# Weight and activation sums of a seven-product FFN, moved from GpSimd to VectorE

## The chip, the cores and the metric

The kernel runs on one core of one Trainium2 chip. The metric is the device time of one execution, in microseconds (us); of several runs the median counts. The engines are TensorE (PE, with PEld for its weight loads), VectorE (DVE), ScalarE (ACT), GpSimd (POOL) and SyncE (SP), which issues most transfers.

## The reference

Two blocks are applied one after the other to x, 256 tokens by 1024 channels in float32. The first has two layers, each of them FFN, mixer, FFN:

```
def _swiglu(x, w_gate, w_up, w_down):
    return (jax.nn.silu(x @ w_gate) * (x @ w_up)) @ w_down
...
    for l in range(DEPTH):
        x = x + 0.5 * _swiglu(_rms_norm(x, norm_ffn1[l]), ffn1_w_gate[l], ffn1_w_up[l], ffn1_w_down[l])
...
        x = x + mix @ w_out[l]
        x = x + 0.5 * _swiglu(_rms_norm(x, norm_ffn2[l]), ffn2_w_gate[l], ffn2_w_up[l], ffn2_w_down[l])
```

The mixer joins an RWKV scan, attention and a convolution. The second block is a hybrid layer with attention, convolution, pooling and another kind of FFN. The change concerns the four FFNs of the first block (inner width 2816), here called FFN 1 to 4 in order of time.

## The kernel before

Every float32 matrix is split into a high part (a cast to fp32r, by ScalarE) and a low part (matrix minus high part, by VectorE), and a product is three products: high by high, low by high, high by low. So each weight tile goes through: a transfer into one of six slots (`gate0`, `up0`, `down0`, `gate1`, `up1`, `down1`, 128x2048 float32, 1 MB), ScalarE's cast, VectorE's subtraction, TensorE's products. The parts live in four staging pairs (gate, up, down, extra); three of them are a ring (`RING`) that the seven products of a step use in turn, the fourth holds tiles of `w_down`.

An FFN has 11 groups of 256 inner columns. The first group is computed plainly. The other ten are five steps (`for s in range(1, SUPER + 1)`), each a pair of groups: gate and up weights of 512 columns, cut into two halves of the 1024 rows. The four quarters are G0 in slot `gate0`, G1 in `up0`, U0 in `gate1`, U1 in `up1`. For both token tiles, gate and up together take eight quarter products; the kernel makes them from seven, P1 to P7, with sums of quarters on the weight side and sums of x on the other. The weight sums of a step are: T1 = G0 + U0 (into the tile `mix`), T2 = T1 + U1 (over `gate0`), T3 = U0 + U1 (over `gate1`), T4 = T2 + G1 (over `up0`). P1 and P2 use G0 and G1 as they are, P3 uses U1, P5 uses T1, P6 T2, P7 T3, P4 T4. The activation sums, once per FFN, are four whole quarters of x (high plus low part, `xg`) and four differences of them that depend on each other; ScalarE and VectorE split these too (`high_x`, L1020; `low_x`, L1127).

The order is written out by hand for each engine, and every engine works through its list strictly in that order:

- TensorE in step s: P1, P2 and a tile of `down` (s = 1) or turn, tile, P2 (s > 1); P6; P5; a tile (1 < s < 5); P7; P3; P4; turn. P6, P5 and P3 write to the bank of P1, so each waits until ScalarE has copied the bank out (`copy`, L1026).
- ScalarE: cast of P6, cast of P5, a tile's cast, cast of P7, silu of the gate (`silu_of`, L1030), copy of P6's result, cast of P3, copy of P5's result, cast of P4, a tile's cast, casts of the next P1 and P2. Weight casts are L1011, tile casts L504.
- VectorE: the gate addition `gate_1` of the step before (L1136), `low_ff` (L1166), `product_of` (L1161), low part of P2, `low_ff`, T3 (`sum_3`, L1152), low parts of P6 and P5 (L1119), a tile's low part (L509), `gate_0` (L1136), low parts of P7, P3, P4, a tile's, `up_1` (L1136), low part of the next P1, a product.
- GpSimd (`pool_layer_ffn`): T1 (L1254), T2 (L1260) and T4 (L1263) of each step, and the activation sums (L1270, L1276): in FFN 1 ahead of the first T1, in the others behind it.
- SyncE: once T4 is made (`t_sum` at 3s), the loads of the next pair, each when its slot's low part is done.

The cast of P7 waits for T3, here by this line of ScalarE's `high_of`:

```
                elif i == P7:
                    act.wait_ge(S["c_added"], 4 * s - 3 + 20 * f + past["c_added"])
```

Of the kernel before, what the change touches and what calls it, by code (L numbers as in the profile page):

```python
# [22 lines left out]
P = 128  # L23
# [33 lines left out]
SUMS = {P5: 1, P6: 2, P4: 3}  # L57
# [82 lines left out]
def chain_plan():  # L140
# [32 lines left out]
    "head_sum": 4, "head_root": 4, "head_inv": 2, "head_rows": 2, "head_spread": 4, "keys_ready": 2, "cl_stat": 2,  # L173
# [3 lines left out]
    "x_sums": 16, "a_high": 8, "a_low": 8, "t_sum": 30, "t_high": 30, "t_split": 30, "p_copied": 30,  # L177
    "c_added": 40, "ff_turned": 20,
# [9 lines left out]
    "cend_ready": 1, "y_mm": 2, "y_sq": 2, "y_gated": 2, "gn_rows": 2,   # L188
# [8 lines left out]
def build(nc, a, out):  # L197
    packed_cols = constants()[1]
    ctx = ExitStack()
    with ctx:  # L200
        def sb(name, shape):
# [473 lines left out]
        def pe_layer_ffn(pe, uses, f, n_norm, front=False, order=HALVES, turns=None):  # L675
# [321 lines left out]
        def act_layer_ffn(act, uses, f):  # L997
            kinds = [FIRST_KINDS[n] for n in ("gate0", "up0")]

            def high_of(s, i):  # L1000
# [27 lines left out]
            def silu_of(s, t):  # L1028
                act.wait_ge(S["c_added"], 4 * s - 2 + 2 * t + 20 * f + past["c_added"])
# [79 lines left out]
        def dve_layer_ffn(dve, uses, f, link):  # L1109
# [38 lines left out]

            def sum_3(s):
                dve.wait_ge(S["t_sum"], 3 * s - 2 + 15 * f + past["t_sum"])  # L1150
                dve.wait_ge(loaded["up1"], uses.now("up1", s - 1) * 16)
                dve.tensor_tensor(slot["gate1"][:, :], slot["gate1"][:, :], slot["up1"][:, :], ALU.add)\  # L1152
                   .then_inc(S["c_added"], 1)

            def product_of(s, t):
# [3 lines left out]
                else:  # L1159
                    dve.wait_ge(S["c_added"], 4 * s - 1 + 20 * f + past["c_added"])  # L1160
# [20 lines left out]
            low_of(1, P1)  # L1181
            sum_half(1, 0)
# [14 lines left out]
            for s in range(1, SUPER + 1):  # L1197
# [6 lines left out]
                sum_3(s)  # L1204
# [26 lines left out]

        def pool_layer_ffn(pool, uses, f, n_norm, front=False):
# [45 lines left out]
            if front:  # L1278
                x_sums()
# [2027 lines left out]
```

## Time and profile before

| what | value |
|---|---|
| median of 3 runs (lowest, highest) | 1645.56 us (1644.0, 1645.57) |
| the profiled execution's own time | 1640.43 us |
| its span | 1638.5 us |
| mean granted TensorE clock | 0.938 |
| busy share PE / DVE / ACT / POOL | 85% / 79% / 53% / 31% |

The span runs from the first to the last instruction. A busy share is an average over stages that have different limits. In rows of the timeline the first number is the start, the second the length, in us from the span's start; the bracket gives the engine's idle time before the instruction and what ended it. The granted clock is 1.00 at 2.4 GHz and 0.50 at 1.2 GHz.

### The profile page before, as it was taken

What the parts mean: (1) busy time and instruction counts of PE and PEld (TensorE: products, weight loads), DVE (VectorE), ACT (ScalarE), POOL (GpSimd) and SP (SyncE); (2) the same over time, 40 slices, a digit from 0 to 9 for tenths busy, and PEclk for the clock granted to TensorE, in tenths of its full rate; (3) what the DMA queues carried; (4) which work ended last, traced back from release to release, by engine and by line L of the source; (5) the groups of instructions that cost most, each with busy time, mean ns of one, the idle gap of its engine ahead of it and who ended that gap; (6) DMA issues with size and microseconds to landing.
All of it is one profiled execution on the core that took longest, in us unless ns stands there. A gap on an engine that the chain in (4) does not pass through costs nothing.

```text
span 1638.5 us, 22438 instructions
## 1 busy us (share of the span) xinstructions
PE 1391.6 (85%) x8981; PEld 1152.4 (70%) x8981; DVE 1295.6 (79%) x1228; ACT 861.1 (53%) x1066; POOL 511.4 (31%) x250
## 2 busy tenths in 40 slices
PE   6788889999758888767888999994788799999997
PEld 5566668987546666645666898783566689878886
DVE  5988876667788888688878776679888867599877
ACT  5455556565544555544555665553455545466554
POOL 8333310086353332253332004907333303300000
PEclk8899999999879999978999999996998999999999
DMA  7444436121444443434442722122444377346541
GB/s 277 154 154 154 154 108 200 46 80 53 154 139 147 154 156 118 154 109 168 154 153 83 225 96 79 41 73 106 172 153 153 131 228 236 104 159 209 197 137 68
DMA packets 129539, 230.79 MB, mean 141 GB/s; under 512 B 4687, under 2 KB 69895, under 8 KB 129189
## 3 DMA queue, kind: packets, MB, share of 16 engines
q1 hardware_dynamic: 126960, 223.75, 40.3%
q10 hardware_dynamic: 1877, 5.59, 0.9%
q8 instruction: 67, 1.10, 0.3%
q0 software_dynamic: 608, 0.12, 0.0%
q14 instruction: 27, 0.22, 0.0%
HBM read 228.39 MB, written 2.63 MB: 141 GB/s over the span
## 4 chain that ended last, share of the span: by engine, by line
PE 49%; DVE 28%; ACT 7%; issue 7%; DMA 5%; POOL 4%; ACTq 0%; POOLq 0%; SPq 0%; DVEq 0%
PE bank L524 33%; DVE w_gate L1152 6%; PE bank L911 4%; DVE down_lo L1119 4%; DVE up_lo L509 3%; DMA w_up<-in_ffn_w_gate_dram 3%; DVE gate_lo L1119 3%; DVE extra_lo L1119 3%; PE bank L915 2%; PE bank L1957 2%; DVE work L1161 2%; DMA w_gate<-in_ffn_w_up_dram 1%; POOL xg L1270 1%; POOL xg L1276 1%; ACT extra_hi L1011 1%
## 5 line engine op out<-in xcount | busy, mean ns | idle before, releaser
L1254 POOL TENSOR_TENSOR mix<-w_gate 128x2048 f32<-128x2048 f32 x20 | 100.9, 5043 | 403.6 <-DMA w_gate<-in_ffn_w_up_dram 403.6
L524 PE MATMUL bank<-down_hi,hT 128*128 128x512 f32 (+1 forms) x352 | 137.9, 453 | 66.4 <-DVE down_lo L1119 36.7
L524 PEld LDWEIGHTS bank<-down_hi,hT 128*128 128x128 f32 x352 | 77.5, 221 | 90.7 <-issue 42.9
L524 PE MATMUL bank<-extra_hi,hT 128*128 128x512 f32 x256 | 96.4, 440 | 41.1 <-DVE work L1136 24.3
L524 PE MATMUL bank<-up_hi,ff_hi 128*128 128x512 f32 x288 | 118.9, 413 | 13.0 <-DVE up_lo L509 13.0
L1260 POOL TENSOR_TENSOR w_gate<-mix,w_up 128x2048 f32<-128x2048 f32 x20 | 93.3, 4663 | 99.4 <-DVE down_lo L1119 44.8
L1152 DVE TENSOR_TENSOR w_gate<-w_gate,w_up 128x2048 f32<-128x2048 f32 x20 | 122.8, 6138 | 0.0
L524 PE MATMUL bank<-up_lo,ff_hi 128*128 128x512 f32 x288 | 115.5, 401 | 0.0
L524 PE MATMUL bank<-up_hi,ff_lo 128*128 128x512 f32 x288 | 115.2, 400 | 0.0
L509 DVE TENSOR_TENSOR up_lo<-w_down,up_hi 128x2048 fp32r<-128x2048 f32 x36 | 100.4, 2789 | 11.6 <-ACT up_hi L504 11.6
L1263 POOL TENSOR_TENSOR w_up<-w_gate,w_up 128x2048 f32<-128x2048 f32 x20 | 93.4, 4670 | 48.6 <-DVE gate_lo L1119 22.6
L504 ACT ACTIVATE up_hi<-w_down 128x2048 fp32r<-128x2048 f32 x36 | 68.9, 1915 | 59.1 <-PE bank L524 59.1
L524 PEld LDWEIGHTS bank<-extra_hi,hT 128*128 128x128 f32 x256 | 53.3, 208 | 60.6 <-DVE work L1136 27.2
L509 DVE TENSOR_TENSOR up_lo<-w_up,up_hi 128x2048 fp32r<-128x2048 f32 (+1 forms) x32 | 74.2, 2317 | 17.7 <-ACT up_hi L504 17.7
L524 PE MATMUL bank<-gate_hi,hT 128*128 128x512 f32 x208 | 73.8, 418 | 15.0 <-ACT work L1026 11.1
L1026 ACT ACTIVATE work<-bank 128x512 f32<-128x512 f32 x60 | 35.5, 592 | 86.7 <-PE bank L524 86.7
L524 PE MATMUL bank<-gate_hi,x_hi 128*128 128x512 f32 x96 | 42.0, 437 | 42.9 <-DVE gate_lo L1119 42.9
L2525 POOL TENSOR_TENSOR proj<-proj 128x512 f32<-128x512 f32 x2 | 2.5, 1274 | 240.4 <-ACT proj L2198 240.4
L524 PE MATMUL bank<-down_lo,hT 128*128 128x512 f32 (+1 forms) x176 | 77.2, 438 | 0.0
L1119 DVE TENSOR_TENSOR down_lo<-w_up,down_hi 128x2048 fp32r<-128x2048 f32 x20 | 63.1, 3153 | 16.0 <-ACT down_hi L1011 16.0
L524 PEld LDWEIGHTS bank<-up_hi,ff_hi 128*128 128x128 f32 x288 | 56.8, 197 | 26.1 <-DVE up_lo L509 14.7
L1119 DVE TENSOR_TENSOR extra_lo<-w_up,extra_hi 128x2048 fp32r<-128x2048 f32 x20 | 56.5, 2824 | 22.5 <-ACT extra_hi L1011 22.5
(460 smaller groups left out, 4316.4 us busy)
## 6 DMA issues: line engine op xcount, KB each, us to landing
w_down<-in_ffn_w_down_dram SPq DMA_DIRECT2D x44, 1024.0 KB, 5.4
w_up<-in_ffn_w_up_dram SPq DMA_DIRECT2D x24, 1024.0 KB, 5.3
w_gate<-in_ffn_w_gate_dram SPq DMA_DIRECT2D x23, 1024.0 KB, 5.1
w_gate<-in_ffn_w_up_dram SPq DMA_DIRECT2D x20, 1024.0 KB, 5.8
w_up<-in_ffn_w_gate_dram SPq DMA_DIRECT2D x20, 1024.0 KB, 5.2
w_up<-in_w_in_dram SPq DMA_DIRECT2D x12, 1024.0 KB, 9.1
w_gate<-in_w_up_dram SPq DMA_DIRECT2D x11, 1024.0 KB, 5.0
w_up<-in_w_up_dram SPq DMA_DIRECT2D x11, 1024.0 KB, 5.1
```

The lines of the kernel that those rows point to most:

```text
L504: act.activation(staged[kind][0][:, 0:cols], slot[sl][:, 0:cols], ACT.Copy).then_inc(high[sl], 1)
L509: dve.tensor_tensor(staged[kind][1][:, 0:cols], slot[sl][:, 0:cols], staged[kind][0][:, 0:cols].bitcast(F32), ALU.subtract).then_inc(split ...
L524: mm = pe.matmul(out_, lhs(l_), rhs(r_), start=first and i == 0, stop=last and i == 2, **kw)
L911: pe.matmul(bank[:, :], w[0][:, c, at], hpair[:, :, c, :], start=c == 0, stop=False)
L915: mm = pe.matmul(bank[:, 0:SEQ], w[1][:, c, at], hT[0][:, c, :], start=False, stop=c == KC - 1)
L1026: act.activation(held[n], psum[0][:, :], ACT.Copy).then_inc(S["p_copied"], 1)
L1119: dve.tensor_tensor(staged[kind][1][:, :], T_FROM[sl][:, :], staged[kind][0][:, :].bitcast(F32), ALU.subtract)\
L1152: dve.tensor_tensor(slot["gate1"][:, :], slot["gate1"][:, :], slot["up1"][:, :], ALU.add)\
L1161: dve.scalar_tensor_tensor(held[t], held[2] if t else psum[0][:, :], -1.0, held[t], ALU.mult, ALU.mult)\
L1254: inc(pool.tensor_tensor(T_FROM["mix"], slot["gate0"][:, :], slot["gate1"][:, :], add))
L1260: inc(pool.tensor_tensor(slot["gate0"][:, :], T_FROM["mix"], slot["up1"][:, :], add))
L1263: inc(pool.tensor_tensor(slot["up0"][:, :], slot["gate0"][:, :], slot["up0"][:, :], add))
```

## The change

GpSimd's function for the FFNs is gone, and VectorE makes T1, T2 and T4 as well as T3, and the activation sums. In each step VectorE makes T1 and T2 where `sum_3` stood, and T3 and T4 between `gate_0` and the low part of P7. The low part of the first P2 moves ahead of the half sums of the first group. T1 gets a signal of its own (`t1_made`); T2, T3 and T4 now count in `t_sum`, and `c_added` counts 30 instead of 40. A signal of the mixer is merged into another (`gn_rows` into `head_inv`).

```
-SUMS = {P5: 1, P6: 2, P4: 3}
+SUMS = {P6: 1, P7: 2, P4: 3}
...
@@ act_layer_ffn, high_of
-                if i in SUMS:
+                if i == P5:
+                    act.wait_ge(S["t1_made"], s + 5 * f + past["t1_made"])
+                elif i in SUMS:
                     act.wait_ge(S["t_sum"], 3 * (s - 1) + SUMS[i] + 15 * f + past["t_sum"])
-                elif i == P7:
-                    act.wait_ge(S["c_added"], 4 * s - 3 + 20 * f + past["c_added"])
...
@@ dve_layer_ffn
+            def sum_1(s):
+                dve.wait_ge(loaded["gate0"], uses.now("gate0", s) * 16)
+                dve.wait_ge(loaded["gate1"], uses.now("gate1", s - 1) * 16)
...
+                dve.tensor_tensor(T_FROM["mix"], slot["gate0"][:, :], slot["gate1"][:, :], ALU.add).then_inc(S["t1_made"], 1)
+
+            def sum_2(s):
+                dve.wait_ge(S["t1_made"], s + 5 * f + past["t1_made"])
+                dve.wait_ge(loaded["up1"], uses.now("up1", s - 1) * 16)
+                dve.wait_ge(S["t_split"], 3 * s - 2 + 15 * f + past["t_split"])
+                dve.tensor_tensor(slot["gate0"][:, :], T_FROM["mix"], slot["up1"][:, :], ALU.add).then_inc(S["t_sum"], 1)
+
             def sum_3(s):
-                dve.wait_ge(S["t_sum"], 3 * s - 2 + 15 * f + past["t_sum"])
-                dve.wait_ge(loaded["up1"], uses.now("up1", s - 1) * 16)
+                dve.wait_ge(loaded["gate1"], uses.now("gate1", s - 1) * 16)
                 dve.tensor_tensor(slot["gate1"][:, :], slot["gate1"][:, :], slot["up1"][:, :], ALU.add)\
-                   .then_inc(S["c_added"], 1)
+                   .then_inc(S["t_sum"], 1)
+
+            def sum_4(s):
+                sums(3 * s - 2)
+                dve.wait_ge(S["t_split"], 3 * s - 1 + 15 * f + past["t_split"])
+                dve.tensor_tensor(slot["up0"][:, :], slot["gate0"][:, :], slot["up0"][:, :], ALU.add).then_inc(S["t_sum"], 1)
+
+            def x_whole(k):
+
+                for t in range(NT):
+                    h_ready(dve, n_norm, 4 * k + 3)
+                    quarter_ = [hT[p_][:, 4 * k:4 * k + 4, t * P:(t + 1) * P].bitcast(F32) for p_ in range(2)]
+                    dve.tensor_tensor(xg[t, k], *quarter_, ALU.add).then_inc(S["x_sums"], 1)
+
+            def x_sums():
+
+                for n, (to, one, two, op) in enumerate((((1, 1), (1, 1), (1, 0), ALU.subtract), ((1, 0), (0, 0), (1, 0), ALU.subtract),
+                                                        ((0, 0), (1, 1), (0, 0), ALU.add), ((0, 1), (0, 0), (0, 1), ALU.subtract))):
+                    dve.wait_ge(S["x_sums"], 4 + n + 8 * f + past["x_sums"])
+                    dve.tensor_tensor(xg[to], xg[one], xg[two], op).then_inc(S["x_sums"], 1)
...
             low_of(1, P1)
+            low_of(1, P2)
             sum_half(1, 0)
             sum_half(1, 1)
...
-            low_of(1, P2)
+            x_whole(0)
             first_hidden()
+            x_whole(1)
+            x_sums()
             low_tile(0)
...
-                sum_3(s)
+                sum_1(s)
+                sum_2(s)
                 low_of(s, P6)
...
                     gate_0(s)
+                sum_3(s)
+                sum_4(s)
                 low_of(s, P7)
...
-        def pool_layer_ffn(pool, uses, f, n_norm, front=False):
...
-                pool_layer_ffn(pool, uses, 0, 0, front=l == 0)
...
-                pool_layer_ffn(pool, uses, 1, 2)
```

## Rows read from the trace of the kernel before

**Rows 1.** The page: busy time by engine; GpSimd's costliest group.
```profile
PE 1391.6 (85%) x8981; PEld 1152.4 (70%) x8981; DVE 1295.6 (79%) x1228; ACT 861.1 (53%) x1066; POOL 511.4 (31%) x250
...
L1254 POOL TENSOR_TENSOR mix<-w_gate 128x2048 f32<-128x2048 f32 x20 | 100.9, 5043 | 403.6 <-DMA w_gate<-in_ffn_w_up_dram 403.6
```

**Rows 2.** Windows, from P1 to P1: first steps, middle three, fifth steps.
```profile
28.65:77.42 48.77, 31.91 (x113) 24.46 (x113) 40.66 (x25) 25.30 (x22) 21.03 (x5) 0.81 0.50 185
431.90:496.82 64.92, 34.90 (x114) 26.45 (x113) 54.92 (x25) 25.95 (x22) 38.85 (x13) 0.74 0.49 176
1105.06:1169.45 64.39, 33.56 (x115) 25.51 (x113) 54.82 (x25) 25.84 (x22) 37.54 (x13) 0.73 0.46 166
77.42:198.19 120.77, 103.19 (x422) 80.60 (x421) 102.58 (x51) 62.81 (x48) 41.83 (x10) 0.94 0.46 155
496.82:617.54 120.72, 100.36 (x424) 78.85 (x422) 106.14 (x52) 61.63 (x48) 39.78 (x10) 0.96 0.45 154
749.30:871.32 122.02, 101.41 (x424) 80.01 (x422) 103.89 (x52) 62.39 (x48) 41.64 (x10) 0.94 0.45 154
1169.45:1290.23 120.78, 102.16 (x423) 80.64 (x422) 102.77 (x52) 62.71 (x48) 40.98 (x10) 0.93 0.46 155
198.19:234.69 36.50, 29.32 (x117) 22.71 (x116) 30.24 (x16) 19.08 (x15) 8.25 (x2) 0.91 0.16 52
1290.23:1325.21 34.98, 27.80 (x117) 21.62 (x116) 30.25 (x16) 19.09 (x15) 8.26 (x2) 0.95 0.21 67
```

**Rows 3.** Timeline of VectorE: steps 2 and 4 of FFN 2.
```profile
496.67 0.69 DVE L1136 TENSOR_TENSOR work<-bank,work 128x512 f32<-128x512 f32 x1 [2.17 <-PE bank L524]
...
501.90 6.33 DVE L1152 TENSOR_TENSOR w_gate<-w_gate,w_up 128x2048 f32<-128x2048 f32 x1
...
576.59 0.69 DVE L1136 TENSOR_TENSOR work<-bank,work 128x512 f32<-128x512 f32 x1 [0.34 <-PE bank L524]
...
583.67 6.33 DVE L1152 TENSOR_TENSOR w_gate<-w_gate,w_up 128x2048 f32<-128x2048 f32 x1
...
594.33 2.28 DVE L509 TENSOR_TENSOR up_lo<-w_down,up_hi 128x2048 fp32r<-128x2048 f32 x1
596.53 0.68 DVE L1136 TENSOR_TENSOR work<-bank,work 128x512 f32<-128x512 f32 x1
```

**Rows 4.** Timeline of ScalarE: silu and copy of P6, step 4.
```profile
597.24 0.72 ACT L1030 ACTIVATE work<-work,small 128x512 f32<-128x512 f32 x1 [5.30 <-DVE work L1136]
597.87 0.58 ACT L1026 ACTIVATE work<-bank 128x512 f32<-128x512 f32 x1
```

**Rows 5.** Timeline of TensorE: first products of P4, P5, P4, P5 (steps 1, 3, 3, 4).
```profile
491.75 0.79 PE L524 MATMUL bank<-extra_hi,hT 128*128 128x512 f32 x1 [6.49 <-DVE work L1136]
...
557.54 0.80 PE L524 MATMUL bank<-gate_hi,hT 128*128 128x512 f32 x1 [3.16 <-ACT work L1026]
...
573.51 0.50 PE L524 MATMUL bank<-gate_hi,hT 128*128 128x512 f32 x1 [0.54 <-DVE work L1136]
...
598.50 0.79 PE L524 MATMUL bank<-extra_hi,hT 128*128 128x512 f32 x1 [3.19 <-ACT work L1026]
```

**Rows 6.** VectorE by line: shortest, median and longest of a sum and a subtraction.
```profile
L1152 DVE TENSOR_TENSOR w_gate<-w_gate,w_up x20: 2283/6332/6611, 51.0 to 1297.1; 128x2048 f32<-128x2048 f32 x20
...
L1127 DVE SCALAR_TENSOR_TENSOR x_lo<-xg,x_hi x12: 682/1552/4849, 49.1 to 1130.7; 128x512 fp32r<-128x512 f32 x12
```

**Rows 7.** Timeline of ScalarE: the cast of P2 in FFNs 2 and 1.
```profile
432.96 1.92 ACT L1011 ACTIVATE down_hi<-w_up 128x2048 fp32r<-128x2048 f32 x1 [5.21 <-DMA w_up<-in_ffn_w_gate_dram]
...
32.02 1.91 ACT L1011 ACTIVATE down_hi<-w_up 128x2048 fp32r<-128x2048 f32 x1 [6.81 <-DMA w_up<-in_ffn_w_gate_dram]
```

**Rows 8.** Windows of single 12-matmul products: P5 (FFN 2), P4 (FFN 2), P5 (FFN 4).
```profile
557.54:561.99 4.45, 4.45 (x13) 3.59 (x14) 3.20 (x2) 1.75 (x1) 0.00 (x0) 0.65 0.98 364
491.75:496.63 4.88, 4.88 (x14) 3.82 (x15) 2.75 (x2) 0.00 (x0) 2.60 (x1) 0.59 0.75 264
1271.86:1274.93 3.07, 3.07 (x13) 2.52 (x14) 2.19 (x2) 1.76 (x1) 0.00 (x0) 1.00 0.99 372
```

In rows 2 and 8 the columns are: stretch, its length, busy us (and instructions) of PE, PEld, DVE, ACT and POOL, the granted TensorE clock, the share of the DMA engines and GB/s.

More of the change, by code:

```diff
@@ L172 @@
 SIGNALS = {
[L173 removed]
+    "head_sum": 4, "head_root": 4, "head_inv": 4, "head_rows": 2, "head_spread": 4, "keys_ready": 2, "cl_stat": 2,
     "gain_ready": 1, "rows_picked": 2, "params_psum": 2, "params_ready": 1,
@@ L1228, in dve_layer_ffn @@
             low_ff(SUPER, 1)
-            uses.layer_ffn()
-        def pool_layer_ffn(pool, uses, f, n_norm, front=False):
-            add, sub = ALU.add, ALU.subtract
-            def inc(ins):
-                ins.then_inc(S["t_sum"], 1)
-            def sums(n):
-                pool.wait_ge(S["t_sum"], n + 15 * f + past["t_sum"])
-            def staged_(n):
-                if n + 15 * f + past["t_split"]:
-                    pool.wait_ge(S["t_split"], n + 15 * f + past["t_split"])
-            def landed(sl, more):
-                pool.wait_ge(loaded[sl], uses.now(sl, more) * 16)
-            def t1(s):
-                staged_(3 * s - 3)
-                if f and s == 1:
-                    pool.wait_ge(S["mix_low"], 5 + past["mix_low"])
-                landed("gate0", s)
-                landed("gate1", s - 1)
-                inc(pool.tensor_tensor(T_FROM["mix"], slot["gate0"][:, :], slot["gate1"][:, :], add))
-            def others(s):
-                landed("up1", s - 1)
-                staged_(3 * s - 2)
-                sums(3 * s - 2)
-                inc(pool.tensor_tensor(slot["gate0"][:, :], T_FROM["mix"], slot["up1"][:, :], add))
-                staged_(3 * s - 1)
-                sums(3 * s - 1)
-                inc(pool.tensor_tensor(slot["up0"][:, :], slot["gate0"][:, :], slot["up0"][:, :], add))
-            def x_sums():
-                for n, (t, k) in enumerate(((0, 0), (1, 0), (0, 1), (1, 1))):
-                    h_ready(pool, n_norm, 4 * k + 3)
-                    quarter_ = [hT[p_][:, 4 * k:4 * k + 4, t * P:(t + 1) * P].bitcast(F32) for p_ in range(2)]
-                    pool.tensor_tensor(xg[t, k], *quarter_, add).then_inc(S["x_sums"], 1)
-                pool.wait_ge(S["x_sums"], 4 + 8 * f + past["x_sums"])
-                for n, (to, one, two, op) in enumerate((((1, 1), (1, 1), (1, 0), sub), ((1, 0), (0, 0), (1, 0), sub),
-                                                        ((0, 0), (1, 1), (0, 0), add), ((0, 1), (0, 0), (0, 1), sub))):
-                    if n:
-                        pool.wait_ge(S["x_sums"], 4 + n + 8 * f + past["x_sums"])
-                    pool.tensor_tensor(xg[to], xg[one], xg[two], op).then_inc(S["x_sums"], 1)
-            if front:
-                x_sums()
-            t1(1)
-            if not front:
-                x_sums()
-            others(1)
-            for s in range(2, SUPER + 1):
-                t1(s)
-                others(s)
@@ L2082, in gn_spread @@
             def gn_spread(k):
-                pe.wait_ge(S["gn_rows"], k + 1 + past["gn_rows"])
+                pe.wait_ge(S["head_inv"], k + 3 + past["head_inv"])
                 for c in range(3):
@@ L2495, in dve_mix @@
                 dve.tensor_copy(gnrows[:, k, :].rearrange("p (h n) -> p h n", h=NH1),
-                                over_heads(gnst[:, 6 * k:6 * k + 6], NH1)).then_inc(S["gn_rows"], 1)
+                                over_heads(gnst[:, 6 * k:6 * k + 6], NH1)).then_inc(S["head_inv"], 1)
             for k in range(2):
```

34 lines of the change are left out of this document (18 added, 16 removed).

## The prediction

> **What bounds the kernel now.** Three engines share the FFN stages. The page's busy line comes first: TensorE is busy 85% of the span, VectorE 79%, GpSimd 31% [rows 1]. Neither of the first two is full, so the time is in waits between them, and the question is which. GpSimd's costliest group is the first weight sum, twenty times about 5 us, idle before it only for its transfer [rows 1].
>
> The windows cut each FFN into its first step (a pair of groups), steps 2 to 4, and step 5 [rows 2]; four FFNs, 20 steps. Read there: a middle step takes 120.7/3 = 40.3 us, of which TensorE works some 34; VectorE works 34 to 35 of it too, GpSimd 14. The first step of FFN 2 takes 64.9 us for less TensorE work: that is the expensive one. FFNs 3 and 4 have first steps like it (three of this kind, the last 64.39 us); FFN 1's takes 48.8 us, because there GpSimd made the activation sums during the front.
>
> Inside a middle step the timelines show the chain. VectorE in order: the third gate addition (L1136), `low_ff`, a product, the P2 low part, `low_ff`, then `sum_3` (L1152), low parts of P6 and P5, a tile's, and `gate_0` (L1136) [rows 3]. Then ScalarE does the silu of `gate_0`, then the copy of P6's result [rows 4], and only that copy lets TensorE start P5, after 3.16 us of idleness [rows 5]. So the distance from VectorE's gate addition to P5's start is on the path: 598.50 - 576.59 = 21.9 us. From P5's start to the next gate addition is TensorE's own work: 576.59 - 557.54 = 19.05 us (step 3), of which 0.54 is a wait [rows 3, 5].
>
> **The change part by part, middle steps.** *Contention goes.* VectorE's sum took 2.28 us at best and 6.33 in the median; the casts' low parts of x 0.68 and 1.55 [rows 6]. The long cases lie beside a GpSimd addition, the best ones not; 6.33 is what was left of such an addition plus 2.28. Without GpSimd I price every VectorE sum at 2.28 us (starts 2.20 apart where nothing is waited for [rows 3]) and every 512-column operation at 0.68 (0.60 apart). The signal renamed in the mixer (`gn_rows` to `head_inv`) costs nothing: the same instruction sends it.
> The Trainium skill says (GPSIMD Engine Reference, Engine selection) that an element-wise operation belongs on VectorE, GpSimd taking about twice as long. The trace agrees on the price, 2.28 against 5.0 [rows 1, 6]. If that were the whole story, P6, P5 and P7 would all be ready sooner and the change would win; what the queues make of it is the next two paragraphs, and they give a loss in the middle steps.
>
> *VectorE's new list.* From the gate addition to the sum: 501.90 - 496.67 = 5.23 us in step 2, where GpSimd stretched one product by 0.14; so 5.1 (step 4 has 7.1, of which GpSimd's part was 1.4 and a late cast of P2 the rest; that cast waits for a load which here is asked for no later relative to it). Then `sum_1` and `sum_2`, the second waiting for the first: 2 x 2.31 = 4.62. Then a new stall: P6's cast on ScalarE can begin only when `sum_2` ends, and VectorE's next instruction is P6's low part. In the old kernel the sum hid that cast. 1.91 [rows 7] + 0.03 = 1.94. Then three low parts, 6.60. So `gate_0` starts 5.1 + 4.62 + 1.94 + 6.60 = 18.3 us after the gate addition, against 596.53 - 576.59 = 19.9 now. Up to here it is 1.6 us better.
>
> *But `sum_3` has moved behind `gate_0`.* ScalarE's queue is: cast of P7, silu, copy of P6, and the cast of P7 now waits for `sum_3`. The silu and the copy are queued behind it, and TensorE's P5 waits for the copy. So from `gate_0`: 0.60, `sum_3` 2.28, cast 1.9 and 0.03, silu 0.63 and copy with hand-over 0.63 [rows 4, 5] = 6.07 us, where it is 598.50 - 596.53 = 1.97 now. P5 starts 18.3 + 6.1 = 24.3 us after the gate addition, against 21.9 (steps 3 and 4) or 20.1 (step 2): 2.4 to 4.2 us later.
>
> *From P5 on.* `sum_4`, three low parts, a tile, `up_1` and the next P1 part take VectorE about 13 of TensorE's 16 us, with ScalarE's casts between them; the last wait here, 0.54 [rows 5], goes, since the long low part before it was GpSimd's doing. Loads of the next pair are issued after `sum_4`, just after P5's start, and are first wanted some 13 us later; where ScalarE waited for such a load outright, it was for 5.21 us [rows 7]. Hidden; if that cover went, the first low part would be late and P1 with it. 18.5 us therefore, plus the clock. TensorE now idles about 7 us before P5 (P6's product ends at 17.1) instead of 3.1. After a 3.16 us gap the granted clock in the product was 0.65 and it took 4.45 us; after 6.49 us [rows 5] it was 0.59 and 4.88 us; with the clock whole it takes 3.07 [rows 8]. I take 4.88: 0.43 more. So 18.95.
>
> A step is 24.3 + 18.95 = 43.2 us, three are 129.7, against 120.77, 120.72, 122.02 and 120.78 [rows 2]: together 518.8 - 484.3 = +34.5 us. Step 5 has no tile between P5 and P7. P5's product starts 24.1 after P1; from there 13.6 to the end of P4 (product 4.7, P7 2.8, `up_1` 0.6, low part 2.3, handover 0.2, product 3.0): 37.7 each, 150.8 in all, against four between 36.50 and 34.98 [rows 2], 142.6 in sum: +8.2.
>
> **First steps.** Count from the start (H) of ScalarE's cast of P2, which waits for its load: 432.96 in FFN 2 [rows 7]. New VectorE list: cast 1.94, P2 low 2.20, two half sums 0.75, row copy 0.45, scaling 0.62, two whole x parts 1.2, three hidden operations 1.8 (each waits for the last), two more x parts 1.2, four dependent x differences 2.8, tile 2.2, four x low parts 2.4: 17.6. Then 4.62 + 1.94 + 2.2 (P6) + 0.6 + 2.2 (P5) = 11.6, and 5.4 to P5's start: 34.6. P5 4.4, copy, cast of P4, its low part, the tile's, `up_1`: P4 starts 12.1 later, next step 3.2 after that. Sum 49.9 us. Next P1 at 482.9 instead of 496.82: -13.9; in FFNs 3 and 4, whose first steps are as long to within half a microsecond, the same count from their own H gives -14.1 and -13.3. P6's own start, H + 24.2 + 2.4, comes at about 460. In FFN 1 the x sums were free and no longer are: 32.02 [rows 7] + 49.9 = 81.9 against 77.42, +4.5; less about 1.3, because two low parts in front of it were stretched and loads are issued sooner: +3.2. First steps in all: -41.3 + 3.2 = -38.1. Bounds: 512-column operations wait up to 0.1 each, some 16 of them, so -31; or the cover of casts is better, -45.
>
> **Sum.** +34.5 + 8.2 - 38.1 = +4.6 us on an execution of 1640.4 us (span 1638.5), so 1645.0 there. That execution lies 5.1 us below the median of the runs, 1645.56; I put the difference on the median: 1650. Per step the bounds are 42.8 (clock no dearer than now) and 45 (a second slow stretch), which over 16 steps is -7 and +28.
>
> **Rivals.** *The clock costs more.* Each step now has gaps of 2.2 and 7 us. If a second stretch falls to the lower level, the product or the tile loses a further 1.4 to 1.8 us: 16 x 1.7 = +27, about 1677. For it: 5.49 us products already occur. Against: after 6.49 us one slow product was all.
> The Trainium skill's rule (TensorE: Matmul & The Clock Gate, HAM oscillation) that each long gap between bursts of products lets the clock fall to half again points the same way; the trace agrees that it fell once in each middle step shown, not that it would fall twice.
>
> *The slow stretch falls into the gap* (faster). Then P5 runs at 3.07, not 4.88: 1.8 less per step, -29 in all steps, 1621; in half of them 1635. It decides for faster from some five steps in sixteen on, where it outweighs 4.6 + 3.3 us. For it: in one step of FFN 4 P5's product had the whole clock [rows 8]. Against: that one had its slow product just before.
>
> *TensorE sees the faster sums everywhere.* If the stall of ScalarE's queue did not reach P5, the step would be 4.1 us shorter, 16 x 4.1 = 66 less: 1584.
> The Trainium skill's rule quoted above (GPSIMD Engine Reference, Engine selection) would end here. Against: the order in `act_layer_ffn` is written out.
>
> *The first steps gain little*, since P2's low part now stands before the half sums that feed the silu: if only half of 41 is won, 1671.
>
> **Chances.** Forecast 0.55 (its own range 1641 to 1660: of it 0.32 slower, 0.16 same, 0.07 faster); clock dearer 0.12; slow stretch in the gap 0.13; faster sums everywhere 0.04; first steps poor 0.06; the rest, steps off by less than a microsecond either way, 0.10. Faster by over 0.2% (3.3 us, about what a measurement tells) 0.28, same 0.20, slower 0.52. The range 1635 to 1670 leaves out the far ends of four rivals.
>
> **What would show it.** No POOL group in the FFNs; L1152's successors and all low parts near 2.28. VectorE's idle before P6's low part about 1.9 by ScalarE. TensorE's idle before P5 about 7 us, released by the copy at L1026, and ScalarE idle before the P7 cast, released by `sum_3`. Steps of 43 us; first steps of 51 us in FFNs 2 to 4. Wrong if P5 comes 22 us or less after the gate addition, or if P4's wait for `up_1` is back.

## The result, and the profile after

| | before | after |
|---|---|---|
| median of 3 runs (lowest, highest) | 1645.56 us (1644.0, 1645.57) | 1656.81 us (1656.74, 1660.07) |
| ratio of after to before, 95% interval | | 1.0078 [1.0055, 1.0101] |
| span of the profiled execution | 1638.5 us | 1655.0 us |
| mean granted TensorE clock | 0.938 | 0.924 |

The change makes the kernel 0.8% slower, 11.3 us by the medians. The profiled execution of before was a quick one, so the two traces differ by 16.5 us; the rows and step times below are of the traces.

The page of the changed kernel, busy time by engine, answers to [rows 1]. VectorE has 92 instructions more and is nevertheless busy 50 us less, since in the FFNs no GpSimd addition stretches its operations any more; TensorE, with the same instructions, is busy 15 us more.

```profile
PE 1407.0 (85%) x8981; PEld 1166.8 (71%) x8981; DVE 1246.0 (75%) x1320; ACT 858.5 (52%) x1066; POOL 162.1 (10%) x158
```

The windows of the changed kernel from P1 to P1 answer to [rows 2]: the first step of FFN 2, its steps 2, 3 and 4, its fifth step; then steps 2 to 4 of FFNs 1, 3 and 4.

```profile
449.04:500.25 51.21, 33.51 (x114) 25.29 (x113) 42.02 (x36) 24.15 (x22) 0.00 (x0) 0.80 0.56 205
500.25:544.51 44.26, 35.31 (x144) 27.92 (x142) 33.47 (x21) 22.46 (x17) 0.00 (x0) 0.88 0.44 162
544.51:588.13 43.62, 34.21 (x143) 27.33 (x141) 33.47 (x21) 20.78 (x16) 0.00 (x0) 0.88 0.41 144
588.13:630.54 42.41, 33.00 (x143) 26.43 (x142) 33.46 (x21) 20.78 (x16) 0.00 (x0) 0.92 0.42 148
630.54:668.78 38.24, 29.75 (x117) 23.00 (x116) 31.02 (x19) 18.86 (x15) 0.00 (x0) 0.87 0.22 71
80.96:212.98 132.02, 102.81 (x424) 81.70 (x421) 100.41 (x61) 64.12 (x49) 0.00 (x0) 0.90 0.41 147
752.48:883.10 130.62, 102.51 (x424) 81.71 (x422) 100.42 (x61) 64.17 (x49) 0.00 (x0) 0.90 0.42 150
1173.21:1304.57 131.36, 103.83 (x423) 82.58 (x422) 100.41 (x61) 63.76 (x49) 0.00 (x0) 0.88 0.42 148
```

In the middle steps of FFN 2 VectorE works 33.5 of 42 to 44 us, and none of its operations is stretched. The rest is waiting, and the timelines of step 4 of FFN 2 say for what. First VectorE (answers to [rows 3]):

```profile
587.98 0.69 DVE L1136 TENSOR_TENSOR work<-bank,work 128x512 f32<-128x512 f32 x1 [0.55 <-PE bank L524]
...
593.07 2.28 DVE L1157 TENSOR_TENSOR mix<-w_gate 128x2048 f32<-128x2048 f32 x1
595.38 2.29 DVE L1163 TENSOR_TENSOR w_gate<-mix,w_up 128x2048 f32<-128x2048 f32 x1
599.66 2.29 DVE L1119 TENSOR_TENSOR gate_lo<-w_gate,gate_hi 128x2048 fp32r<-128x2048 f32 x1 [1.98 <-ACT gate_hi L1011]
...
606.27 0.68 DVE L1136 TENSOR_TENSOR work<-bank,work 128x512 f32<-128x512 f32 x1
606.87 2.28 DVE L1167 TENSOR_TENSOR w_gate<-w_gate,w_up 128x2048 f32<-128x2048 f32 x1
```

Then ScalarE of the same step (answers to [rows 4]), and TensorE's first P5 product (answers to [rows 5]):

```profile
609.19 1.91 ACT L1011 ACTIVATE down_hi<-w_gate 128x2048 fp32r<-128x2048 f32 x1 [5.96 <-DVE w_gate L1167]
611.00 0.70 ACT L1030 ACTIVATE work<-work,small 128x512 f32<-128x512 f32 x1
611.62 0.58 ACT L1026 ACTIVATE work<-bank 128x512 f32<-128x512 f32 x1
```

```profile
612.25 0.80 PE L524 MATMUL bank<-extra_hi,hT 128*128 128x512 f32 x1 [7.15 <-ACT work L1026]
```

Read them as one chain. The gate addition starts at 587.98; VectorE's sums of 2.28 us follow; it stalls 1.98 us on P6's cast; `gate_0` starts at 606.27, 18.3 us after the gate addition. ScalarE, idle for 5.96 us, gets P7's cast only from `sum_3` (L1167), then silu, then the copy; TensorE, idle for 7.15 us, gets P5 from the copy. 612.25 - 587.98 = 24.3 us. Before, this was 21.9 with a TensorE gap of 3.19 us [rows 3, 5].

### The profile page after: what moved, and what is told of

Its sections match the earlier page's. It is cut to its first block, busy times and chain, and to the rows that moved or that the text cites. A ratio compares the mean times of both kernels' runs of the same rounds, so it can differ in the third digit from the quotient of the medians.

```text
span 1655.0 us, 22416 instructions
## 1 busy us (share of the span) xinstructions
PE 1407.0 (85%) x8981; PEld 1166.8 (71%) x8981; DVE 1246.0 (75%) x1320; ACT 858.5 (52%) x1066; POOL 162.1 (10%) x158
## 4 chain that ended last, share of the span: by engine, by line
PE 55%; DVE 27%; ACT 9%; issue 5%; DMA 3%; POOL 1%; ACTq 0%; DVEq 0%; POOLq 0%; SPq 0%
PE bank L524 38%; PE bank L911 4%; DMA w_up<-in_ffn_w_gate_dram 3%; DVE up_lo L509 3%; DVE extra_lo L1119 3%; DVE down_lo L1119 3%; DVE w_gate L1163 3%; DVE mix L1157 3%; DVE w_gate L1167 3%; PE bank L915 2%; PE bank L1940 2%; DVE gate_lo L1119 2%; ACT work L1030 1%; ACT extra_hi L1011 1%; ACT gate_hi L1011 1%
## 5 line engine op out<-in xcount | busy, mean ns | idle before, releaser
L524 PE MATMUL bank<-extra_hi,hT 128*128 128x512 f32 x256 | 99.8, 454 | 51.6 <-ACT work L1026 40.7
L509 DVE TENSOR_TENSOR up_lo<-w_down,up_hi 128x2048 fp32r<-128x2048 f32 x36 | 82.3, 2287 | 33.9 <-ACT up_hi L504 33.9
L1011 ACT ACTIVATE gate_hi<-w_gate 128x2048 fp32r<-128x2048 f32 x20 | 38.3, 1914 | 104.5 <-DVE w_gate L1163 53.6
L504 ACT ACTIVATE up_hi<-w_down 128x2048 fp32r<-128x2048 f32 x36 | 68.6, 1907 | 42.5 <-PE bank L524 38.4
L1011 ACT ACTIVATE extra_hi<-w_gate 128x2048 fp32r<-128x2048 f32 x20 | 38.3, 1913 | 75.7 <-DVE w_gate L1163 45.9
L1011 ACT ACTIVATE down_hi<-w_gate 128x2048 fp32r<-128x2048 f32 x20 | 38.2, 1911 | 71.0 <-DVE w_gate L1167 46.1
L1119 DVE TENSOR_TENSOR down_lo<-w_up,down_hi 128x2048 fp32r<-128x2048 f32 x20 | 45.8, 2289 | 35.0 <-ACT down_hi L1011 35.0
L524 PEld LDWEIGHTS bank<-gate_hi,hT 128*128 128x128 f32 x208 | 43.0, 207 | 41.2 <-ACT work L1026 30.4
L524 PE MATMUL bank<-hT,up_hi 128*128 128x256 f32 x384 | 71.0, 286 | 0.9 <-DVE hT L1398 0.9
L1119 DVE TENSOR_TENSOR extra_lo<-w_up,extra_hi 128x2048 fp32r<-128x2048 f32 x20 | 45.8, 2291 | 29.8 <-ACT extra_hi L1011 29.8
```

Of the source, the lines that this page charges most:

```text
L504: act.activation(staged[kind][0][:, 0:cols], slot[sl][:, 0:cols], ACT.Copy).then_inc(high[sl], 1)
L509: dve.tensor_tensor(staged[kind][1][:, 0:cols], slot[sl][:, 0:cols], staged[kind][0][:, 0:cols].bitcast(F32), ALU.subtract).then_inc(split ...
L524: mm = pe.matmul(out_, lhs(l_), rhs(r_), start=first and i == 0, stop=last and i == 2, **kw)
L1011: act.activation(staged[kind][0][:, :], T_FROM[sl][:, :], ACT.Copy)\
L1119: dve.tensor_tensor(staged[kind][1][:, :], T_FROM[sl][:, :], staged[kind][0][:, :].bitcast(F32), ALU.subtract)\
```

## The experiments

Each ran beside the kernel before, and a ratio is to those runs, with its 95% interval. Line numbers in some kernels are off by one. The "turn" is TensorE's transposes of the hidden tile, which stand between P1 and the tile's product. Where means over 16 steps are given, they are those of steps 2 to 5 of the four FFNs in the trace.

**1. `sum_3` back to the head of the step** (changed kernel).

```
                 sum_2(s)
+                sum_3(s)
                 low_of(s, P6)
...
-                sum_3(s)
                 sum_4(s)
```

> The changed kernel with sum_3 back in its old place, directly behind sum_2 and ahead of the low part of P6; all four sums stay on VectorE. My theory: the loss in the middle steps comes from the place of sum_3, because ScalarE's cast of P7 waits for it with the silu and the copy that release P5 behind it. Then P5 starts about 20.5 us after the gate addition instead of 24.3, TensorE's gap before it is about 3.5 us, a middle step takes 39 to 40 us, and the whole is 1585 to 1600 us. It would also hide the cast of P6 behind sum_3. Rival, that VectorE's amount of work sets the step: nothing is removed from it, so the time stays at 1657 us.

Measured: 1580.56 us, ratio 0.9597 [0.9581, 0.9613]. It beats both kernels, the changed one by 76 us, by the move of one instruction. VectorE in step 4 of FFN 2:

```profile
562.44 0.69 DVE L1136 TENSOR_TENSOR work<-bank,work 128x512 f32<-128x512 f32 x1 [0.55 <-PE bank L524]
...
572.05 2.28 DVE L1167 TENSOR_TENSOR w_gate<-w_gate,w_up 128x2048 f32<-128x2048 f32 x1
574.26 2.28 DVE L1119 TENSOR_TENSOR gate_lo<-w_gate,gate_hi 128x2048 fp32r<-128x2048 f32 x1
...
580.86 0.68 DVE L1136 TENSOR_TENSOR work<-bank,work 128x512 f32<-128x512 f32 x1
```

There is no bracket before P6's low part at 574.26: the sum covers P6's cast, which was the 1.98 us stall. `gate_0` comes 18.4 us after the gate addition, as late as in the changed kernel; the whole gain lies behind it, where silu and copy follow at once:

```profile
582.84 0.75 PE L524 MATMUL bank<-extra_hi,hT 128*128 128x512 f32 x1 [3.15 <-ACT work L1026]
```

P5 starts 20.4 us after the gate addition, not 24.3. Step 4 of FFN 2 is one of the four best steps, though: in the other twelve `sum_1` starts 6.1 to 8.9 us after the gate addition and not 5.1, because the load of the next P2 is late (see experiments 6 to 9). Over the 16 steps P5 starts 22.1 us after the gate addition, and 24.7 in the changed kernel.

**2. `sum_3` late in the kernel before.** GpSimd keeps its sums; VectorE's one sum goes behind `gate_0`.

```
-                sum_3(s)
                 low_of(s, P6)
...
                     gate_0(s)
+                sum_3(s)
                 low_of(s, P7)
```

(The counts that the casts, the silu and P2 wait for are moved to match.)

> The kernel before, with VectorE's one weight sum (sum 3, gate1+up1) taken from the head of the step to behind gate addition 0, where the changed kernel has it; GpSimd keeps all its sums. Theory (the place costs by itself: sum 3 and the cast of P7 then stand in a row between gate addition 0 and the copy that frees bank 0 for P5): P5 starts about 6 us after gate addition 0 and not 2, of which at most 2.3 is given back by the shorter head of the step, so 2.4 to 4.7 us in each of 20 steps: 1645 + 48 to 94, 1690 to 1740 us. Rival (the place costs only together with the other three sums on VectorE, because here the head of the step waits for GpSimd anyway and P7's cast would be hidden): 1640 to 1660.

Measured: 1686.24 us, ratio 1.0263 [1.0235, 1.0292], +43 us. The place costs by itself; the loss is 5 us short of the lower end. In step 4 `gate_0` came 17.7 us after the gate addition, the full 2.3 us earlier, and P5 6.0 us behind it: 23.6 against 21.9, so 1.7 a step. The lower end had been a slip: 6 less 2 less 2.3 is 1.7, not 2.4. The trace has the changed kernel's picture with GpSimd present, first ScalarE's and then TensorE's row (step 4 of FFN 2, gate addition at 596.83):

```profile
617.40 1.91 ACT L1011 ACTIVATE down_hi<-w_gate 128x2048 fp32r<-128x2048 f32 x1 [8.11 <-DVE w_gate L1152]
```

```profile
620.46 0.80 PE L524 MATMUL bank<-extra_hi,hT 128*128 128x512 f32 x1 [7.18 <-ACT work L1026]
```

Not all of the loss is the place's. This trace is 48.4 us longer than that of before, 38.4 of them in the steps of the four FFNs, 3.1 in a dip of the clock before FFN 4 (see "Outside" below) and 6.9 ahead of the P1 of FFN 1. There GpSimd's x additions stretched a low part of the front to 4.68 us (1.99 before), and the load behind it was late. Whether every execution has this, one trace can't tell; if so, the place costs nearer 2.2% than 2.6% here.

The two edits of the change can now be set side by side:

| | `sum_3` at the head | `sum_3` behind `gate_0` |
|---|---|---|
| GpSimd makes T1, T2, T4 and the x sums | 1 (before) | 1.0263 |
| VectorE makes all | 0.9597 | 1.0078 (the change) |

VectorE's sums are worth 4.0% in the one place and 1.8% in the other (1.0078/1.0263); the place costs 2.6% with GpSimd and 5.0% without (1.0078/0.9597). The change is a gain of 4.0% and a larger loss of 5.0%.

**3. The first steps alone.** The kernel before, with VectorE making the sums of step 1 and the x sums, and the first P2's low part early; GpSimd makes those of steps 2 to 5.

Of its edit, the part in the steps:

```
+                if s == 1:
+                    own_sums(1)
+                    own_sums(2)
                 sum_3(s)
...
+                if s == 1:
+                    own_sums(3)
                 low_of(s, P7)
```

> The kernel before, with the changed kernel's work of the first steps alone: VectorE makes sums 1, 2 and 4 of step 1 and the eight activation sums, and makes the low part of the first P2 before the second half's sums; GpSimd keeps sums 1, 2 and 4 of steps 2 to 5. It parts the two terms of the prediction. Theory (the first steps gain, the middle and the fifth lose, and they simply add): the first steps of the changed kernel took 13.7, 12.9 and 13.3 us less in FFN 2 to 4 and 5.2 us more in FFN 1, together 34.9 less, so 1645 - 35 = 1610 us, 1603 to 1617, with steps 2 to 5 as before (40.3 each, and 35.6). Rival A (what the first steps gain comes with a VectorE that no longer shares anything with GpSimd later, so that it is not to be had alone): 1625 us or more. Rival B (FFN 1's extra time comes from the low part of P2 and the activation sums and falls away, since sum 3 stands early here): 1600 or less.

Measured: 1607.87 us, ratio 0.9786 [0.9759, 0.9813], 36 us less; 1610 was expected. The gain of the first steps can be had alone, and in its full size. What is left for steps 2 to 5 of the changed kernel is then some +47 by difference (11.3 + 36), and 50.2 in the traces; those steps were not changed alone, so that the two terms simply add is not shown from their side.

**4. Only the x sums on GpSimd again** (changed kernel).

```
-            x_whole(0)
             first_hidden()
-            x_whole(1)
-            x_sums()
```

(GpSimd gets back a function with these eight additions.)

> The changed kernel, but the activation sums are made by GpSimd as before; the weight sums stay on VectorE. If only VectorE's amount of work counts in the first steps, they lose 5.2 us each (eight 512-column operations), in all 1636 to 1640 us. Rival, contention: GpSimd's eight additions lie beside VectorE's low parts and stretch them by as much or more, so the whole is 1650 to 1662 us. VectorE's row for the low parts of x tells: 0.68 us or 1.5.

Measured: 1653.18 us, ratio 1.0048 [1.0033, 1.0064]: 4 us less than the changed kernel, not 17 to 21. The time is in the range given for contention, but the row named to tell the two apart says that the first steps are free of it: three low parts of x take 1.89 us, as in the changed kernel. The first steps did gain, 2.3, 3.7 and 3.7 us in FFNs 2 to 4 and 7.5 in FFN 1, 17.3 in all. It was lost again ahead of them: 3.2, 1.7 and 1.8 us before the P1 of FFNs 2, 3 and 4, and 6.8 before that of FFN 1 (at 33.79 and not 26.95 us). This is contention after all. Ahead of FFNs 2 to 4 GpSimd's additions stretch two low parts to 3.39 and 2.71 us (2.28 alone), and for FFN 1 the rows of VectorE and ScalarE show it:

```profile
13.16 5.29 DVE L3104 TENSOR_TENSOR down_lo<-w_gate,down_hi 128x1024 fp32r<-128x1024 f32 x1
```

```profile
28.48 1.91 ACT L1011 ACTIVATE extra_hi<-w_gate 128x2048 fp32r<-128x2048 f32 x1 [9.70 <-DMA w_gate<-in_ffn_w_gate_dram]
```

Beside GpSimd's additions this low part of the front takes 5.29 us, where it takes 1.22 in the changed kernel. The next load is issued 2.8 us later for it (at 18.54 and not 15.70), lands later still, and P1's cast waits for it.

**5. P2's low part back behind the scaling** (changed kernel).

```
             low_of(1, P1)
-            low_of(1, P2)
...
+            low_of(1, P2)
             x_whole(0)
```

> The changed kernel with the low part of the first P2 back behind the scaling of the gate. My theory: VectorE's sum of work ahead of P6 is the same in either order, so within 3 us of the changed kernel, 1654 to 1660 us. Rival, that this move carried the gain of the first steps: they become 3 us or more longer each, 1667 us or more.

Measured: 1658.25 us, ratio 1.0073 [1.0056, 1.009]. No difference from the changed kernel that the runs can tell; that part of the change is worth nothing measurable.

**6. Silu and copy ahead of P7's cast** (changed kernel, `sum_3` stays late).

```
-                high_of(s, P7)
                 silu_of(s, 0)
                 copy(s, 1, P6)
+                high_of(s, P7)
```

> The changed kernel with ScalarE's list alone altered: silu and copy of P6 stand ahead of the cast of P7. VectorE's list is that of the changed kernel. My theory, from the other side: P5 starts 20.3 us after the gate addition, the gap before it is about 3 us, steps of 39 us, the whole 1583 to 1600 us. Rival, that sum_3's 2.3 us on VectorE ahead of P7, P3 and P4 is what costs: the step stays at 43 us and the whole at 1650 to 1657 us.

Measured: 1617.84 us, ratio 0.9843 [0.9817, 0.9869]. 39 us less than the changed kernel, where 57 to 74 were expected. P5 did start 1.98 us after `gate_0`, in step 4 with a gap of 1.58 us. The rest is given back a little later, where the casts end up waiting for the last load (ScalarE, end of step 4 of FFN 2):

```profile
612.02 1.91 ACT L1011 ACTIVATE gate_hi<-w_up 128x2048 fp32r<-128x2048 f32 x1 [7.22 <-DMA w_up<-in_ffn_w_gate_dram]
613.84 0.58 ACT L1034 ACTIVATE ff_hi<-bank 128x512 fp32r<-128x512 f32 x1
```

The cast of the next P2 stands ahead of the hidden tile's cast (L1034), and TensorE's turn and VectorE's `low_ff` wait for that one.

**7. The same, with the next P2's cast behind it** (kernel of 6).

```
                     high_ff(s - 1, 0)
                     silu_of(s - 1, 1)
+                    high_of(s, P2)
                 copy(s, 0, P1)
...
                     high_of(s + 1, P1)
-                    high_of(s + 1, P2)
```

> The changed kernel with silu and copy ahead of P7's cast (1617.8 us by itself, where 1583 to 1600 was expected), and ScalarE's cast of the next step's P2 moved from the end of the step to behind the cast of the hidden tile's first half and its silu. Theory (what was given back came of this cast: it waits 5.6 to 7.2 us for the last load, and the cast of the hidden tile stands behind it): the transposes for the second half start 2 to 4 us earlier in each of steps 2 to 5: 12 to 16 such steps, 1565 to 1598 us. Rival (the load is late for whoever needs it: VectorE's low part of P2 then waits the same, ahead of the low part of the hidden tile and of the sums): 1608 to 1620.

Measured: 1607.66 us, ratio 0.9786 [0.9757, 0.9815]: 10 us less, 0.3 below the rival's range and 10 above the theory's. TensorE's wait before the turn is gone, but the load isn't earlier for that: VectorE's P2 part now waits 1.1 us for its cast, and the sums stand behind it. In step 4 TensorE's gap before P5 is back at 3.15 us and the product takes 5.49 us, where it took 3.07 in experiment 6.

**8. Copy ahead of the silu** (kernel of 1).

```
-                silu_of(s, 0)
                 copy(s, 1, P6)
+                silu_of(s, 0)
```

> The changed kernel with sum 3 back directly behind sum 2 (1580.6 us by itself), and on ScalarE the copy of P6's bank ahead of the silu of the first half, the two in the other order. There P6's product ended at 579.7 us and the copy ran only at 582.2, behind gate addition 0 (580.9) and the silu (581.6). Theory (P5 waits for this copy, the copy for the silu's place alone): the copy runs at about 579.8, P5 starts 2.5 us earlier in each of steps 2 to 5, and since TensorE's gap there was 3.15 us, all of it counts: 16 x 2.5 = 40 us less, 1535 to 1548. Rival (VectorE's queue is the bound there: it stood idle only 0.55 us before the next gate addition): less than a third of it, 1568 to 1580.

Measured: 1578.3 us, ratio 0.9595 [0.9567, 0.9623]: nothing, beside experiment 1. The theory's local half is right, as TensorE's P5 in step 4 of FFN 2 shows:

```profile
576.55 0.50 PE L524 MATMUL bank<-extra_hi,hT 128*128 128x512 f32 x1 [0.69 <-ACT work L1026]
```

The gap of 3.15 us is 0.69, and P5's product takes 3.0 us where it took 3.9 on average. The rival's range holds, but its reason, the amount in VectorE's queue, is not what took the gain back: VectorE itself waits 5.54 us there, for a cast that stands behind the load. ScalarE and then TensorE show the load again (end of step 4).

```profile
597.17 1.91 ACT L1011 ACTIVATE gate_hi<-w_up 128x2048 fp32r<-128x2048 f32 x1 [7.35 <-DMA w_up<-in_ffn_w_gate_dram]
598.99 0.58 ACT L1034 ACTIVATE ff_hi<-bank 128x512 fp32r<-128x512 f32 x1
```

```profile
600.96 0.46 PE L814 MATMUL bank<-cst,work 128*128 128x128 f32 x1 [4.42 <-DVE work L1195]
```

Over the 16 steps `sum_1` starts 8.8 us after the gate addition, and 6.8 in experiment 1, so that P5 comes no earlier than there (22.2 and 22.1 us after it). What its faster product saves, 11.5 us in steps 2 to 4, the fifth steps lose (148.9 us against 137.7). In that of FFN 2, P7's whole product runs slow, in 5.46 us, behind a gap of 2.67.

**9. Down tile 2s loaded last** (kernel of 8).

```
                 if s < SUPER:
                     gate(0, s + 1)
-                tile(2 * s)
-                if s < SUPER:
                     up(0, s + 1)
                     up(1, s + 1)
                     gate(1, s + 1)
+                tile(2 * s)
```

> The kernel of e7_copy_first with one load later in SyncE's queue: the down tile 2s, which is needed only in the middle of the next step, is loaded behind the two up quarters and the second gate quarter of step s+1 and not ahead of them. In e7 P5 started 0.7 us behind P6's product as was wanted, but the time did not fall: ScalarE's cast of the next P2 then waited 6.0 and 7.4 us for the load of the second gate quarter, the cast of the hidden tile stood behind it, and TensorE stood 3.1 and 4.4 us before the transposes. Theory (five loads of 1 MB stand in a row at some 390 GB/s, 2.7 us each, and the last one sets it): that load lands 2.7 us earlier, and so do the transposes, in each of steps 2 to 5: 1578 - 30 to 45, 1533 to 1550 us. Rival (the load is late because its buffer comes free late, or the tile is then missed elsewhere): 1570 us or more.

Measured: 1548.66 us, ratio 0.9433 [0.9398, 0.9469], 30 us less than 8. The wait before the turn at the end of step 4 falls from 4.42 to 1.78 us. From the issue of the load that P2's cast waits for to that cast it was 10.56 us in experiment 8 (586.61 to 597.17) and is 7.90 here (572.04 to 579.94), 2.7 less with one load fewer ahead of it. The kernel is 5.7% below the one before.

```profile
579.94 1.92 ACT L1010 ACTIVATE gate_hi<-w_up 128x2048 fp32r<-128x2048 f32 x1 [4.68 <-DMA w_up<-in_ffn_w_gate_dram]
```

```profile
583.73 0.66 PE L813 MATMUL bank<-cst,work 128*128 128x128 f32 x4 [1.78 <-DVE work L1194]
```

**10. And P2's cast late as in 7** (kernel of 9).

```
                     silu_of(s - 1, 1)
+                    high_of(s, P2)
...
                     high_of(s + 1, P1)
-                    high_of(s + 1, P2)
```

> The kernel of e10_tile_load_last, and ScalarE's cast of the next P2 behind the cast of the hidden tile's first half and its silu (as in e8). Theory (of the wait for the load there is by now 1 to 2 us left in front of the hidden tile's cast; VectorE's low part of P2, which stands behind it, keeps the sums from gaining as much): 0.5 to 2 us in each of 16 steps less than e10, 8 to 30 us. Rival (VectorE's order gives all of it back, or the clock does, as TensorE then waits before P6): the same as e10 within 5 us.

Measured: 1547.34 us, ratio 0.9423 [0.9389, 0.9456]. The rival: the same as 9. The traces say that it is the clock more than VectorE's order. Over the 16 steps `sum_1` starts 0.4 us earlier (6.3 and not 6.7 us after the gate addition), but TensorE stands 3.3 us before P6 and not 2.5, P6's product is slow (4.2 to 4.6 us, 3.0 otherwise) in 14 of the steps and not in 7, and P5, which now waits for little but P6, starts 0.3 us later.

**11. The load order of 9 in the changed kernel.**

```
-                tile(2 * s)
-                if s < SUPER:
...
                     gate(1, s + 1)
+                tile(2 * s)
```

> The changed kernel with nothing but the down tile 2s loaded behind the other loads of step s+1. In its second steps the cast of the next P2 waited 4.6 us for the second gate quarter and the cast of the hidden tile stood behind it (the low part of the hidden tile then came 1.7 us late); in its middle steps TensorE waited before P5 for the sums and not for a load. Theory (the load order matters only where the sum's place doesn't already hold the step up): the second steps gain 1 to 2 us each, 4 to 8 us together, 1648 to 1655 us. Rival (the late load costs the changed kernel as much as it cost e7): 1630 us or less. No gain at all, 1655 to 1660, if the second step's loss came from TensorE's clock or from the cast's own place.

Measured: 1655.87 us, ratio 1.0077 [1.006, 1.0094]: no gain in the whole time. In the trace the second steps do gain, 174.8 us against 179.0 in the four FFNs, the least the theory asked for. The load came earlier, but P2's cast still stood ahead of the hidden tile's cast: in step 2 of FFN 2 P5 came 25.0 us after the gate addition and not 25.6. With the late `sum_3` in place the load order brings nothing that the whole time shows; with it gone, the same edit is worth 30 us.

## Why the prediction was right, and where its sizes were off

The forecast, 1650 us and slower, holds: 1656.8 lies in the range and in the likeliest case's own range. Its mechanism is shown from both sides, by undoing it alone (experiment 1, -76 us) and by doing it alone (experiment 2, +43 us). The direction was less safe than that: it was what is left of +42.7 and -38.1, a forecast of +4.6 where the runs show +11.3, and an error of an eighth in either term would have turned it. The prediction gave slower no more than 0.52.

| term | forecast | trace |
|---|---|---|
| steps 2 to 4, four FFNs | +34.5 | +40.0 (524.3 against 484.3) |
| fifth steps | +8.2 | +10.2 (152.8 against 142.6) |
| first steps | -38.1 | -36.4 |
| outside the FFNs' five steps | 0 | +2.7 |
| sum | +4.6 | +16.5 |

The first step of FFN 1 is counted by its end, as in the forecast: the next P1 comes 3.5 us later (80.96 against 77.42), where +3.2 was forecast. Those of FFNs 2 to 4 are 13.7, 12.9 and 13.3 us shorter.

*The road to `gate_0`* was forecast at 18.3 us and took 18.3 in step 4, its parts 5.09, 4.6, 1.98 and 6.6 as priced. *The road from `gate_0` to P5* was forecast at 6.07 and took 5.98. Both are right.

*Middle steps, 43.2 us each.* The third and fourth steps came to 173.3 and 172.1 us over four FFNs, against 172.8. The second steps came to 179.0, and that is the whole miss of the term. The step of the prediction whose size was off is the head's 5.1 us, which I had taken to stand whatever the loads do ("asked for no later relative to it"). In step 2 of FFN 2 ScalarE and VectorE show otherwise:

```profile
500.03 1.92 ACT L1011 ACTIVATE gate_hi<-w_up 128x2048 fp32r<-128x2048 f32 x1 [4.62 <-DMA w_up<-in_ffn_w_gate_dram]
...
501.84 0.58 ACT L1034 ACTIVATE ff_hi<-bank 128x512 fp32r<-128x512 f32 x1
```

```profile
500.10 0.69 DVE L1136 TENSOR_TENSOR work<-bank,work 128x512 f32<-128x512 f32 x1 [0.37 <-PE bank L524]
502.46 0.69 DVE L1200 TENSOR_TENSOR ff_lo<-bank,ff_hi 128x512 fp32r<-128x512 f32 x1 [1.67 <-ACT ff_hi L1034]
...
506.48 2.28 DVE L1157 TENSOR_TENSOR mix<-w_gate 128x2048 f32<-128x2048 f32 x1
```

Where a shorter step precedes, the load has less time; the cast of P2 comes after the gate addition, and `sum_1` starts 6.4 us after it and not 5.1. In the four second steps it starts 7.4, 6.4, 6.7 and 6.1 us after it, 6.3 us too late in all, which is the miss of 6.2; in every later step it is 5.1. Experiment 11 confirms the cause: with the load earlier, these heads are 5.4, 5.8, 5.6 and 5.7 us. I had named this cover ("hidden; if that cover went"), but looked for it at P1, not at the cast queued ahead of the hidden tile's. Experiments 1 and 6 to 9 show the same wait as the next limit of every faster version.

*The clock.* After the gap of 7 us I took 4.88 us for P5's product. Windows of single P5 products in FFN 2 (columns as in [rows 8]) show three sizes, 4.94 on average; the 0.50 of the first is the lower level of 1.2 GHz throughout, the other two are mixtures of both levels:

```profile
568.62:574.12 5.50, 5.50 (x13) 4.35 (x14) 3.61 (x2) 1.75 (x1) 0.00 (x0) 0.50 0.96 337
612.25:616.63 4.38, 4.38 (x13) 3.52 (x14) 3.60 (x2) 1.74 (x1) 0.00 (x0) 0.67 0.94 314
525.66:530.61 4.95, 4.95 (x13) 3.94 (x14) 3.60 (x2) 1.75 (x1) 0.00 (x0) 0.58 0.94 325
```

From P5's start to the next gate addition it took 19.4 us in step 3 and 18.1 in step 4, and 18.9 on average over the twelve middle steps, against 18.95. The rival "the clock costs more" did not come as a cost: behind P5 there was no second slow stretch. There was one ahead of it, in 7 of the 16 steps (P6's product 4.2 to 4.6 us, 4.59 in step 2 of FFN 2), but P5 waited for VectorE's chain then and lost nothing by it. The rival "slow stretch in the gap" did not come either: P5's product took 4.4 to 5.5 us in all 16 steps. *Faster sums everywhere* was forecast at 1584 us for the case that ScalarE's queue doesn't stall: experiment 1 takes that stall away and measures 1580.6. The given reason against it (the written-out order) was right; that the figure fits is in part luck. Steps 2 to 5 gave 60.5 of the 66 us, since the late load took some back, and the first steps, which the rival did not count, gave 12.1 more. That run agrees with the rule of the Trainium skill (GPSIMD Engine Reference, Engine selection) that element-wise work belongs on VectorE, once the order lets it: sums of 2.28 us, and 4% less time. *First steps poor* fell: 51.2 us in FFN 2, against 51.0 forecast (482.9 - 431.9). Experiment 5 shows that of the reasons for that gain the early low part of P2 carries nothing; experiment 4 that the eight x sums still cost VectorE 2.3 to 3.7 us in each of the first steps of FFNs 2 to 4; the rest, shown together by experiment 3, is that step 1 no longer waits for GpSimd.

*Fifth steps* were 2.0 us dearer than forecast in all, 0.5 each. P5 started where it was forecast, 24.1 us after P1, but its product took 5.49, 5.27, 5.28 and 4.53 us, and 4.7 was forecast: 1.8 of the 2.0.

*Outside.* Of the +2.7 us nearly all (+3.0) is in the stretch before FFN 4, the end of the mixer and the norm, where the code is the same. Windows with 447 TensorE matmuls each, of the changed kernel and of the kernel before:

```profile
1064.00:1122.09 58.09, 56.29 (x447) 45.34 (x444) 43.32 (x59) 30.12 (x50) 17.88 (x13) 0.94 0.23 72
```

```profile
1050.00:1105.06 55.06, 53.14 (x447) 42.74 (x443) 43.15 (x59) 30.09 (x50) 17.87 (x13) 1.00 0.24 76
```

TensorE does the same work in 3.15 us more at a granted clock of 0.94 against 1.00. It does not take the change to have this. The kernel of experiment 2, where GpSimd makes the sums, shows the same there:

```profile
1083.12:1141.21 58.09, 56.25 (x447) 45.33 (x444) 43.29 (x59) 30.11 (x50) 17.88 (x13) 0.94 0.23 72
```

The matching stretch before FFN 2 is 197.2 us long in the traces of before, of the changed kernel and of experiment 2, and 3 us longer in those of experiments 1 and 3; before FFN 4 experiment 3 has the short one. So some 3 us of the 16.5 come and go. What sets it off stays open. And the profiled execution of before lay 5.1 us below its median, which I carried over to the forecast; the changed kernel's lies on its own median, so the medians differ by 11.3 us only.

## What to carry to other kernels

Before an operation is moved to a faster engine, write down what the queue of the *next* engine then has in front of the one instruction that everybody waits for: here the sums became twice as fast, and the kernel lost because one of them, and a cast behind it, slid in front of a copy of 0.6 us. Keep what frees a buffer or bank ahead of what only prepares the next one (this paid by itself in experiment 6, not in experiment 8), and cover each cast by an unrelated instruction of its consumer. When a wait is taken away and the time stays, look for the next one at the queue's far end: the last load of a row of five held back every faster version here, and the order of the loads was worth 30 us once it mattered and nothing measurable before.

## What the runs showed of the hardware

A gap can cost TensorE more than its own length, and not only before P5. In experiment 8 the gaps of 3.09 and 4.42 us before the turns were followed by tile products of 8.10 and 7.01 us, where one without a gap ahead took 5.63. First the row of the shorter gap, then windows of that kernel, granted clock third from the end:

```profile
561.03 1.12 PE L814 MATMUL bank<-cst,work 128*128 128x128 f32 x4 [3.09 <-DVE work L1195]
```

```profile
561.80:569.90 8.10, 8.10 (x27) 6.50 (x26) 8.07 (x5) 2.16 (x2) 0.00 (x0) 0.69 0.01 2
579.46:585.09 5.63, 5.63 (x26) 4.66 (x25) 5.63 (x4) 3.10 (x3) 0.00 (x0) 1.00 0.70 234
601.71:608.72 7.01, 7.01 (x27) 5.68 (x26) 6.98 (x5) 1.05 (x2) 0.00 (x0) 0.81 0.00 0
```

The Trainium skill says (TensorE: Matmul & The Clock Gate, HAM oscillation) that long gaps between bursts let the clock fall again; the trace agrees, with 0.69 and 0.81. But the price does not follow the gap's length: of these two the longer was followed by the faster product. So experiment 8 paid for the late load twice, in the gap and in the product behind it; how much of the whole time each took was not measured apart. The dip before FFN 4, with TensorE busy 97% of the window, was the other surprise: TensorE's idle time in it adds up to 1.8 us, no more than in the window at the whole clock.
